# Second gate-and-up group of a two-layer decoder trunk: seven block products of 256 columns in place of eight

## The diff under test

For each block of group 1 the weights of gate and up are one 256 x 1024 matrix in four units (G1 and G2 are the two halves of the gate piece along the contraction, U1 and U2 those of the up piece), and the input is four blocks (b11, b12 of the first half of the contraction, b21, b22 of the second; 256 positions each). Strassen's scheme in Winograd's form gives the four results by seven block products of 12 matmuls each, 84 matmuls of 256 columns for each block. GpSimd makes four sums of weights (128x512) for each block, and once in each layer the sums of the input (ten operations of 128x1024). ScalarE and VectorE split seven units of 128x512 for each block instead of two pieces of 128x1024, and move partial results out of PSUM. The code is unrolled where it was a loop. In layer 0 the last fetches of modulation column 10 follow the input sums on GpSimd, and those of column 11 follow the whole group.

```diff
+        def input_sums(l):                                   # GpSimd
+            pool.wait_ge(piece_used, used(l, DN_P[0] - 1))
+            pool.wait_ge(affine_done, at_tile(2 * l, T - 1))
...
+            t_op(t1_a, hi(b12), hi(b11), ALU.subtract)
+            t_op(t1_b, lo(b12), lo(b11), ALU.subtract)
+            t_op(t1_b, t1_a, t1_b, ALU.add)
+            t_op(t2_b, hi(b22), t1_b, ALU.subtract)
+            nc.gpsimd.tensor_tensor(t2_b, t2_b, lo(b22), ALU.add).then_inc(t_raw, 2)
+            pool.wait_ge(t_raw, 4 * lap7(l) + 2)
+            pool.wait_ge(gt_taken, 2 * l + 2)
+            t_op(t4_b, hi(b21), t2_b, ALU.subtract)
+            nc.gpsimd.tensor_tensor(t4_b, t4_b, lo(b21), ALU.add).then_inc(t_raw, 1)
+            t_op(own(hT_lo_raw, b12), lo(b22), lo(b12), ALU.subtract)
+            t_op(own(hT_hi_raw, b12), hi(b22), hi(b12), ALU.subtract)
+            nc.gpsimd.tensor_tensor(own(hT_lo_raw, b12), own(hT_hi_raw, b12), own(hT_lo_raw, b12), ALU.add)\
+                .then_inc(t_raw, 1)
+        def weight_sums(l):                                  # GpSimd
+            for f in range(SEVEN_F):
...
+                nc.gpsimd.tensor_tensor(sum_row("S1", f), up[:, 0:HALF], up[:, HALF:PW], ALU.add)\
+                    .then_inc(weights_summed, 1)
...
+                nc.gpsimd.tensor_tensor(sum_row("S3", f), gate[:, 0:HALF], up[:, 0:HALF], ALU.subtract)\
+                    .then_inc(weights_summed, 1)
+                pool.wait_ge(unit_lo, at_own(l, "G1", f))
+                pool.wait_ge(weights_summed, at_sum(l, "S3", f))
+                nc.gpsimd.tensor_tensor(gate[:, 0:HALF], sum_row("S1", f), gate[:, 0:HALF], ALU.subtract)\
+                    .then_inc(weights_summed, 1)
...
+                nc.gpsimd.tensor_tensor(sum_row("S4", f), gate[:, HALF:PW], gate[:, 0:HALF], ALU.subtract)\
+                    .then_inc(weights_summed, 1)
...
                 if l == 0:
                     base = 5 * KD + RING
-                    with pool.Fori(0, FG[0] // 2) as i:
+                    turns = FG[0] // 2 - int(0 in SEVEN)
+                    with pool.Fori(0, turns) as i:
...
+                if l in SEVEN:
+                    input_sums(l)
+                    if l == 0:
+                        ada_fetch(6 * DEPTH * KD - KD)
+                        pool.wait_ge(ada_used, ring_place(6 * DEPTH * KD - KD))
+                    weight_sums(l)
+                    if l == 0:
+                        pool.wait_ge(unit_lo, at_own(l, "S4", SEVEN_F - 1))
+                        pool.wait_ge(p4_done, at_f(l, SEVEN_F - 1))
+                        ada_fetch(6 * DEPTH * KD)
...
+            def gate_up_seven(l):                            # TensorE
+                parts = {"G1": (hT_hi, hT_lo, b11), "G2": (hT_hi, hT_lo, b21), "S4": (hT_hi, hT_lo, b22),
+                         "S3": (hT_hi, hT_lo, b12)}
+                rows = {"S1": (t1_hi, t1_lo), "S2": (t2_hi, t2_lo), "U2": (t4_hi, t4_lo)}
+                def product(dst, kind, f, first, last):
...
+                    for k in range(KD // 2):
+                        w = hi[:, k * P:(k + 1) * P]
+                        pe.matmul(dst, w, m_hi[:, k, :], start=first and k == 0, stop=False,
+                                  skip_group_check=not first)
+                        pe.matmul(dst, w, m_lo[:, k, :], start=False, stop=False, skip_group_check=not first)
...
+                    for k in range(KD // 2):
+                        m = pe.matmul(dst, lo[:, k * P:(k + 1) * P], m_hi[:, k, :], start=False,
+                                      stop=last and k == KD // 2 - 1, skip_group_check=not first)
+                    return m
...
+                def p6(f):
...
+                    pe.wait_ge(p1_taken, at_f(l, f))
+                    product(a_sum(f), "S2", f, False, True).then_inc(p6_done, 1)
+                def p7(f):
...
+                    pe.wait_ge(p16_taken, at_f(l, f))
+                    product(a_sum(f), "S3", f, False, True).then_inc(p7_done, 1)
+                def p4(f):
+                    pe.wait_ge(p167_taken, at_f(l, f))
+                    product(a_sum(f), "U2", f, False, True).then_inc(p4_done, 1)
...
+                def slots_used(done, f, pieces):
+                    pe.wait_ge(done, at_f(l, f))
+                    nc.tensor.sem_inc(piece_used, pieces)
+                pe.wait_ge(z_done, at_z(l, DN00, T - 1))
+                for part in (p1, p2, p6, p5, p7):
+                    part(0)
+                for f in range(1, SEVEN_F):
+                    p1(f)
+                    p4(f - 1)
+                    p6(f)
+                    p3(f - 1)
+                    if f == SEVEN_F - 1:
+                        slots_used(p3_done, f - 1, 2 * SEVEN_F - 3)
+                    p7(f)
+                    p2(f)
+                    p5(f)
+                f = SEVEN_F - 1
+                p4(f)
+                slots_used(p4_done, f, 2)
+                p3(f)
+                slots_used(p3_done, f, 1)
...
-                convert(l, GU_P[1] + 4)                      # ScalarE
-                feed(l, 1)
+                if l in SEVEN:
+                    for n, upto in enumerate((DN_P[0] + 8, DN_P[0] + 9, DN_P[0] + 10, GU_P[1])):
+                        convert(l, upto)
+                        split_input(l, (0, 1, 3, 2)[n])
+                    feed_seven(l)
...
                 for half in range(2):                        # VectorE
                     q = DN00 + half
-                    convert(l, PHASES[q][0] + PHASES[q][1] + (3, 2)[half])
+                    ahead = (3, 0 if l in SEVEN else 2)[half]
+                    convert(l, PHASES[q][0] + PHASES[q][1] + ahead)
+                    if l in SEVEN:
+                        for n in ((0, 1), (3, 2))[half]:
+                            split_input(l, n)
+                        if half == 1:
+                            for kind in ("G1", "S2", "S3", "G2"):
+                                unit(l, kind, 0)
                     for t in range(T):
                         residual(l, q, t, True)
                     if (l, half) == (0, 0):
                         ada_group(10)
-                convert(l, GU_P[1] + 4)
-                feed(l, 1)
+                if l in SEVEN:
+                    feed_seven(l)
```

The order of one block's work inside VectorE's `feed_seven`, with the same units and partial results as in ScalarE's:

```diff
+                for f in range(1, SEVEN_F):
+                    ahead = f + 1 < SEVEN_F
+                    sum_up2(f - 1)
+                    unit(l, "S1", f)
+                    if ahead:
+                        unit(l, "G1", f + 1)
+                    multiply_first(f - 1)
+                    unit(l, "U2", f)
+                    if ahead:
+                        unit(l, "S2", f + 1)
+                    sum_gate2(f - 1)
+                    unit(l, "S4", f)
+                    multiply_second(f - 1)
+                    if ahead:
+                        unit(l, "S3", f + 1)
+                    sum_gate1(f)
+                    if ahead:
+                        unit(l, "G2", f + 1)
...
+                    low_half(f - 1)
```

More of the change, by code:

```diff
@@ L53, with unit_order @@
 GU_BANK = (4, 0)
+SEVEN = (0, 1)
+SEVEN_F = FG[1]
+UNIT_ROWS = HALF
+COLS = SEQ // 2
+A_BANK, C_BANK, E_BANK = (0, 1), 2, 3
+def unit_order():
+    first = [("G1", 0), ("S2", 0), ("S3", 0), ("G2", 0), ("S1", 0), ("U2", 0)]
+    for f in range(SEVEN_F):
+        ahead = f + 1 < SEVEN_F
+        first += [("G1", f + 1)] if ahead else []
+        first += [("U2", f)] if f > 0 else []
+        first += [("S2", f + 1)] if ahead else []
+        first += [("S4", f)]
+        first += [("S3", f + 1), ("G2", f + 1), ("S1", f + 1)] if ahead else []
+    return first
+OWN_UNITS = [u for u in unit_order() if u[0] not in ("G2", "U2")]
+UNIT_SLOT = {"S2": (0, 0), "S4": (0, 1), "G1": (1, 0), "U2": (1, 1), "S3": (2, 0), "G2": (2, 1), "S1": (3, 0)}
+SUMS = ("S1", "S3", "S2", "S4")
 UNITS = [("A", t) for t in range(T)] + [("B", 0), ("B", 1), ("B", 3), ("B", 2)]
@@ L131, in build_trunk @@
         xs = sb("xs", [P, T, D_MODEL])
+        with ExitStack() as behind:
+            hT_hi_raw = sb("hT_hi_raw", [P, KD, SEQ], on=behind)
+            hT_lo_raw = sb("hT_lo_raw", [P, KD, SEQ], on=behind)
+            t4_lo = sb("t4_lo", [P, KD // 2, COLS], F32R, on=behind)
+            sb("ada_slots", [P, RING - 1, PW], on=behind)
+            t4_hi = sb("t4_hi", [P, KD // 2, COLS], F32R, on=behind)
+            t2_hi = sb("t2_hi", [P, KD // 2, COLS], F32R, on=behind)
+            sb("second_acc_and_gate", [P, 2, PW], on=behind)
+            t1_hi = sb("t1_hi", [P, KD // 2, COLS], F32R, on=behind)
+            t1_lo = sb("t1_lo", [P, KD // 2, COLS], F32R, on=behind)
         hT_hi = sb("hT_hi", [P, KD, SEQ], F32R)
@@ L204, in build_trunk, with quarters @@
             ztmp = sb("ztmp", [P, HALF], on=ffn)
+            with ExitStack() as unrounded:
+                t2_raw = sb("t2_raw", [P, PW], on=unrounded)
+            t2_lo = sb("t2_lo", [P, KD // 2, COLS], F32R, on=ffn)
+        def quarters(row):
```

(205 more changed lines are left out.)

108 lines of the change are left out of this document (106 added, 2 removed).

## The program it belongs to

```python
D_MODEL, SEQ, DEPTH = 1024, 512, 2

def swiglu(h, w_gate, w_up, w_down):
    return (jax.nn.silu(h @ w_gate) * (h @ w_up)) @ w_down

for l in range(DEPTH):
    mod = (c_act @ w_ada[l] + b_ada[l])[:, None, :]
    sh1, sc1, gt1, sh2, sc2, gt2 = jnp.split(mod, 6, axis=-1)
    ...                      # mixer (attention), gate, layer norm
    h = x * (1.0 + sc2) + sh2
    y = swiglu(h, w_gate[l], w_up[l], w_down[l])
    x = layer_norm(ALPHA * x + (1.0 + gt2) * y, ln2_g[l], ln2_b[l])
```

## Baseline

| | before |
|---|---|
| time, median of 3 runs | 1267.54 us (1266.77 to 1268.41) |
| span of the profiled execution | 1267.1 us |
| TensorE busy (matmuls) | 1230.2 us, 97% |
| VectorE busy | 805.6 us, 64% |
| ScalarE busy | 514.9 us, 41% |
| GpSimd busy | 282.9 us, 22% |
| granted TensorE clock, 40 slices of the span | nine tenths or more in each |
| one 128x1024 weight rounding on ScalarE in this group | 1057 ns |
| one row of the modulation matrix (512 KB), issue to landing, median | 5.4 us |
| one accumulation of such a row on VectorE | 1283 ns |

### Its profile

One profiled execution on the slowest core, in us unless ns is written; L12 is line 12 of the kernel. 1 busy time (PEld: TensorE's weight loads), 2 busy tenths in 40 slices (PEclk: granted clock), 3 DMA queues, 4 the chain that ended last, 5 costly groups with the idle time before them and its releaser, 6 DMA issues. The chain is left out here.

```text
span 1267.1 us, 18297 instructions
## 1 busy us (share of the span) xinstructions
PE 1230.2 (97%) x6362; PEld 1028.0 (81%) x6362; DVE 805.6 (64%) x1404; ACT 514.9 (41%) x1031; POOL 282.9 (22%) x285
## 2 busy tenths in 40 slices
PE   5999999999999999999999999899999999999997
PEld 4888887889888888888888688778988888888886
DVE  6899987777878774333776699756733355433338
ACT  4556668354333212222154566862533322222220
POOL 4247237501112010000007466670000000000000
PEclk9999999999999999999999999999999999999999
DMA  9872001424888553222523120111232223222211
GB/s 357 310 254 95 18 18 51 152 110 158 276 283 277 186 190 129 97 99 99 178 88 107 61 67 1 51 67 67 90 109 99 99 100 133 100 100 96 89 64 66
DMA packets 44849, 158.28 MB, mean 125 GB/s; under 512 B 5872, under 2 KB 5872, under 8 KB 44784
## 3 DMA queue, kind: packets, MB, share of 16 engines
q1 hardware_dynamic: 30528, 109.07, 24.6%
q0 software_dynamic: 12960, 47.19, 11.0%
q10 hardware_dynamic: 1296, 1.17, 0.3%
HBM read 155.31 MB, written 2.10 MB: 124 GB/s over the span
## 5 line engine op out<-in xcount | busy, mean ns | idle before, releaser
L663 PE MATMUL bank<-hT_hi,w_hi 128*128 128x512 f32 x640 | 249.4, 390 | 0.0
L665 PE MATMUL bank<-hT_hi,w_lo 128*128 128x512 f32 x640 | 249.0, 389 | 0.0
L664 PE MATMUL bank<-hT_lo,w_hi 128*128 128x512 f32 x640 | 249.0, 389 | 0.0
L2012 DVE TENSOR_TENSOR w_lo<-w_raw,w_hi 128x1024 fp32r<-128x1024 f32 x88 | 107.8, 1225 | 144.8 <-ACT w_hi L1475 144.8
L1314 ACT ACTIVATE w_hi<-w_raw 128x1024 fp32r<-128x1024 f32 x96 | 100.8, 1061 | 199.1 <-PE bank L665 184.7
L1475 ACT ACTIVATE w_hi<-w_raw 128x1024 fp32r<-128x1024 f32 x88 | 93.0, 1057 | 161.1 <-PE bank L665 155.8
L663 PE MATMUL bank<-w_hi,hT_hi 128*128 128x512 f32 (+2 forms) x392 | 148.0, 377 | 3.0 <-ACT pq L1352 2.0
L1590 DVE TENSOR_TENSOR w_lo<-w_raw,w_hi 128x1024 fp32r<-128x1024 f32 x88 | 114.1, 1311 | 56.0 <-ACT w_hi L1314 54.6
L665 PE MATMUL bank<-w_hi,hT_lo 128*128 128x512 f32 (+2 forms) x392 | 142.5, 364 | 0.0
L664 PE MATMUL bank<-w_lo,hT_hi 128*128 128x512 f32 (+2 forms) x392 | 142.4, 363 | 0.0
L664 PEld LDWEIGHTS bank<-hT_lo,w_hi 128*128 128x128 f32 x640 | 120.2, 188 | 24.9
(11 more groups left out here) (220 smaller groups left out, 2209.9 us busy)
## 6 DMA issues: line engine op xcount, KB each, us to landing
w_raw<-in_weights SPq DMA_DIRECT2D x184, 512.0 KB, 3.5
ada_w<-in_w_ada POOLq DMA_DIRECT2D x76, 512.0 KB, 5.4
ada_w<-in_w_ada SPq DMA_DIRECT2D x4, 512.0 KB, 6.7
qT<-in_w_ada SPq DMA_DIRECT2D x4, 512.0 KB, 10.1
xs<-in_x SPq DMA_DIRECT2D x4, 512.0 KB, 16.6
g_row<-in_ln_row POOLq DMA_DIRECT2D x4, 512.0 KB, 5.2
b_row<-in_ln_row POOLq DMA_DIRECT2D x4, 512.0 KB, 6.3
trunk_out<-xs SPq DMA_DIRECT2D x8, 256.0 KB, 2.0
```

The source lines that it names most:

```text
L663: pe.matmul(dst, a_hi, b_hi, start=first, stop=False)
L664: pe.matmul(dst, a_hi, b_lo, start=False, stop=False)
L665: return pe.matmul(dst, a_lo, b_hi, start=False, stop=last)
L2012: nc.vector.tensor_tensor(w_lo[:, s, :], w_raw[:, s, :], w_hi[:, s, :].bitcast(F32), ALU.subtract).then_inc(lo_ready, 1)
```

## Expected

The prediction took TensorE to bound the kernel where the change acts, its matmuls following without a gap at full clock. It summed 1267.5 - 16 + 5 + 2 = 1258 us, range 1250 to 1267.

## Measured

The kernel now needs 2.1% more time.

The kernel after takes 1294.52 us (1294.08 to 1295.09) against 1267.97 us in the same comparison: the ratio is 1.0214, 95% interval 1.0199 to 1.0228. It is 26.6 us slower.

What follows compares the result with a forecast made beforehand.

Steps and rivals of the forecast that it cites:

- The pace of 256-column matmuls: Group 1's gate and up: 256-column matmuls take 0.120 us each, so a block goes from 10.9 to 10.1 us.
- The other engines should keep up: Per 10.1 us block: VectorE about 7.5 us, GpSimd sums about 5.2, ScalarE some 6.7; no wait in steady state.
- The other side named: Slowed in-order ScalarE and VectorE miss a partial result per block: 1.2 us in each of 20, 1282 us; slower: 0.14.
- The stop in the second half of group 0's down product (DN01) in layer 0: Late modulation column 10 starts DN01's conversions 8 us later; TensorE has 2.5 us in hand, stands still about 5 us.
- Layer 1 was given no loss: The forecast gave something back in layer 0 only, about 5 us; its sum has no such term for layer 1.
- Two microseconds for edges of the groups: TensorE waiting for its own products to drain, and the groups' start and end, cost perhaps 2 us.
- 16 us of gain: Gate and up of group 1: blocks going from 10.9 to 10.1 us save 16 us over 20 blocks.

## Review

### Why the prediction was wrong

The prediction was 1258 us, faster by 10 (range 1250 to 1267); the kernel took 1294.5 us, slower by 26.6. The main cause is that VectorE's operations with two operands in SBUF last about two to three times as long while GpSimd does an operation that reads SBUF. The change put GpSimd's sums beside a VectorE that was to do more work: in the seven-product group VectorE was 66.4 of 70 us busy, and each block took 11.09 us in place of the 10.08 us of its matmuls. With GpSimd's four weight sums of each block replaced by fills (memsets) of about the same length that read nothing, the kernel took 1277.7 us; with sums of the same size for which nobody waited it took 1295.3 us. With the ten input sums of each layer replaced by such fills it took 1283.0 us.

Point by point:

- **The pace of 256-column matmuls: right.** 84 matmuls at 0.120 us make 10.08 us for a block in place of 10.9. The trace after has this pace, and with fills in place of the weight sums two blocks came 10.08 us apart.
- **"The other engines should keep up": the step that failed.** The prediction took 0.683 us for a VectorE operation of 128x512, measured where GpSimd added nothing, summed 7.5 us for a block and expected no wait. After the change the same operation on `gu` took 1451 ns on average, and the splits of units read from the weight ring 1205 ns, so VectorE needed about 11.2 us for a block and TensorE waited for its partial results. Operations with one operand in PSUM kept their 0.42 us throughout. The Trainium skill, "SBUF — State Buffer", section "Who interferes with whom", says that a VectorE instruction with two SBUF inputs contends with a GpSimd instruction that reads SBUF, and not with one that only writes it. The runs agree on both halves: 0.68 us became 1.44 to 1.79 us beside sums, and stayed 0.69 us beside memsets. The reading was to be had from the kernel before: in its attention stage four VectorE conversions took 8.88 us beside GpSimd's operations, and elsewhere one takes 1.22 us.
- **The other side named: the right mechanism for VectorE, with a smaller price.** The prediction had named "in-order ScalarE and VectorE, slowed by GpSimd beside them" as the way to a slower kernel, at 1.2 us a block. The loss was 1.0 us a block, and the two groups alone made the kernel 5 us slower: 111.3 and 111.1 us against 108.8. ScalarE was not slowed: its roundings of 128x512 units took 627 ns on average with the sums and 629 ns with fills in their place.
- **The stop in the second half of group 0's down product (DN01) in layer 0: found, for another reason, and too small.** 5 us were forecast because the last four rows of modulation column 10, which GpSimd fetches behind the input sums and VectorE accumulates, would come late. The rows cost 1.8 us of VectorE's waiting, less than the 2.3 us before; their fetches came 4.5 us after the last sum had ended, and what they waited for was VectorE. The stop was 14.6 us, and the two down stretches, half clock included, grew by 21.8 us. Aligned on the first matmul of that down product, VectorE's start on that column was 16.2 us late: 6.7 us ahead of the splits of the first two input sums into high and low part, waiting in order for those sums; 6.7 us in the two splits, of which 2.4 would be their time alone; 2.8 us in slowed residuals. That the splits stand ahead of the residuals in VectorE's order was in the diff, and they were not in the sum at all.
- **Layer 1 was given no loss.** It lost 4.9 us in its down product, for the same reason and without any column: with fills in place of the input sums it lost nothing.
- **Two microseconds for edges of the groups: about right.** With fills in place of the weight sums a group took 102.3 and 102.4 us where its matmuls need 100.8, so 3 us for two layers.

In sum: 16 us of gain were forecast in the two groups, and 5 us of loss came, of which 18 us go back when GpSimd's weight sums read nothing (111.3 to 102.3 and 111.1 to 102.4). 5 us of loss were forecast in the down product of group 0, and 21.8 came, of which 11.3 go back when the input sums read nothing. The last 10.5 us, in layer 0, are by the trace VectorE waiting in its order for those sums and doing their splits; they were not removed alone. With the splits put behind the residuals and conversions, the kernel took 1286.7 us: the down products gave back 16.4 us, and the groups took 9.1 of it again, as other operations then ran beside the sums. With that order and fills in place of the weight sums it took 1265.7 us, 0.14% (0.05 to 0.24) less than before the change; its layer 1, where no stop was left, was 6.5 us shorter than before. Fills in place of all sums at once were not tried in either order, nor were sums on another engine.

### What to carry to other kernels

Before work is given to an idle engine, look in the trace for a stretch where it and its neighbour both work, and take the durations from there: here the same VectorE operation lasts 0.68 us alone and 1.4 to 1.8 us beside GpSimd, and the busy share of an engine measured beside an idle one says nothing of that. A scheme that saves an eighth of the matmuls has to be costed by the pace of its own shape (0.120 us for half the columns of 0.227 us), which left 7% here, and then by the extra passes of the engines that feed it. A new operation in an in-order queue is costed by what it waits for and by all that stands behind it, not by its own time.

### What was not expected of the hardware

- Both engines pay when they meet: VectorE's 128x1024 split went from 1.22 to 3.42 us, and GpSimd's 128x512 sum from 1.30 to 1.75 us. A GpSimd memset of 128x512 (0.53 us) beside the same operations left them at 0.69 us.
- SCALAR_TENSOR_TENSOR with both tensors in SBUF is slowed as TENSOR_TENSOR is: the residual's second half took up to 2.18 us in place of 0.69, and its first half, which reads PSUM, stayed at 0.68.
- A stop of TensorE of 3.0 us in layer 1 was followed by eight matmuls of 512 columns that started 0.43 us apart in place of 0.227 (the clock of 1.2 in place of 2.4 GHz; granted clock 0.79 and 0.87 from 1100 to 1105 us and from 1105 to 1110), so that short stop cost 4.9 us.
